# Sinks, masks and row minimum of a windowed attention moved from TensorE into one VectorE pass

### What is the reference?

```python
sink_g = sink.astype(jnp.float32).reshape(N_KV_HEADS, GQA_GROUP)[None, :, :, None, None]
def block(b):                       # 128 queries
    ...
    valid = in_window & (key_pos >= 0) & (key_pos < S)
    s_ctx = jnp.einsum('bqkgd,bnkd->bkgqn', qb, k_c, preferred_element_type=jnp.float32) * scale
    s_loc = jnp.einsum('bqkgd,bnkd->bkgqn', qb, kb, preferred_element_type=jnp.float32) * scale
    s_loc = jnp.where(valid, s_loc, NEG_INF)
    sink_col = jnp.broadcast_to(sink_g, s_ctx.shape[:-1] + (1,))
    p = jax.nn.softmax(jnp.concatenate([s_ctx, s_loc, sink_col], axis=-1), axis=-1).astype(vb.dtype)
    return (jnp.einsum('bkgqn,bnkd->bqkgd', p[..., :L], v_c)
            + jnp.einsum('bkgqn,bnkd->bqkgd', p[..., L:L + band], vb))
# the context queries do the same with s_ctx and the sink alone
```

### Which lines change?

Masks, sinks and minimum become one VectorE pass: it reads the scores in PSUM and a mask row in SBUF, takes mask minus scores, writes that to SBUF, and takes the minimum with minus the sink. ScalarE's exponential works in place on that row, with the scale -1 and the minimum as bias; GpSimd writes minus the sink into the row's last column ahead of it. The sink matmul and the mask matmuls go, and the scores of step n wait for VectorE's pass of step n - 2, not for the exponential. In TensorE's step the values and the turn stand ahead of the scores. In VectorE's step the next query's factor and the laying down stand ahead of the pass.

```diff
-            at = 1024 * (n % 2)
+            local, rest = score_at(n)
...
-            pe.wait_ge(*act_done.at("masks"))
...
             if n >= 2:
-                pe.wait_ge(*act_done.at(("exp", n - 2)))
-            pe.wait_ge(*dve_done.at("sinks"))
-            pe.matmul(PSF[:, at + 510 - nl:at + 512 - nl], PART64, SNK[:, 4 * g + place_of(hh), :], True, True)
+                pe.wait_ge(*dve_done.at(("mx", n - 2)))
             if nl:
-                o = PSF[:, at + 512 - nl:at + 512]
+                o = PSF[:, local:local + nl]
                 pe.matmul(o, w, KHH[:, g, lo * P:hi * P], True, False)
-                pe.matmul(o, w, KLL[:, g, lo * P:hi * P], False, False)
-                a, b = {0: (1, 2), 1: (0, 3), 2: (0, 3), 3: (0, 1)}[blk]
-                m = MROW[:, 0:3 * P] if b == 3 else MROW[:, 2 * P:3 * P] if blk == 0 else MROW[:, 0:P]
-                pe.matmul(o[:, a * P:b * P], IDR[:, :], m, False, True)
-            o = PSF[:, at + 512:at + 768]
+                pe.matmul(o, w, KLL[:, g, lo * P:hi * P], False, True)
+            o = PSF[:, rest:rest + L]
...
             for n in range(NIT + VLAG):
                 g, it, blk, hh = step_of(n)
-                if n < NIT:
-                    pe_scores(pe, n)
                 if n >= 8 and n % 4 == 0:
                     pe_values(pe, n // 4 - 2)
                 if 0 <= n - LAG < NIT:
...
+                if n < NIT:
+                    pe_scores(pe, n)
                 if n < 72 and it < 12:
                     pe_part(pe, g, it)
...
-            if n >= 4:
-                act.wait_ge(*pe_done.at(("pt", n - 4)))
+            act.wait_ge(*pool_done.at(("sink", n)))
             act.wait_ge(*dve_done.at(("mx", n)))
-            act.activation(PM[n % 4][:, 0:258 + nl], score_row(n), ACT.Exp, bias=column(nmx, n),
-                           accum_out=column(sums, n)).then_inc(*act_done.done(("exp", n)))
+            p = prob_row(n, 1)
+            act.activation(p, p, ACT.Exp, bias=column(nmx, n), scale=-1.0, accum_out=column(sums, n)).then_inc(
+                *act_done.done(("exp", n)))
...
+                if n in PART_AT:
+                    dve_part(dve, *PART_AT[n])
+                if 0 <= n - LAG < NIT and has_local(n - LAG):
+                    dve_laid(dve, n - LAG)
                 if n < NIT:
                     dve_max(dve, n)
                 if n and n % 2 == 0 and n <= NIT:
                     dve_rec(dve, n - 2)
                     weigh(dve, dve_done, n - 2)
-                if n in PART_AT:
-                    dve_part(dve, *PART_AT[n])
                 if n >= 9 and n % 4 == 1:
                     dve_fold(dve, n // 4 - 2)
-                if 0 <= n - LAG < NIT and has_local(n - LAG):
-                    dve_laid(dve, n - LAG)
...
         def dve_max(dve, n):
+
+            dve.wait_ge(*act_done.at("masks"))
             dve.wait_ge(*pe_done.at(("ms", n)))
-            dve.reduce_max_negated(column(nmx, n), score_row(n)).then_inc(*dve_done.done(("mx", n)))
+            if n >= 4:
+                dve.wait_ge(*pe_done.at(("pt", n - 4)))
+            dve.tensor_tensor_reduce(prob_row(n), score_row(n), mask_row(n), -1.0, minus_sink(n), ALU.add, ALU.min,
+                                     column(nmx, n)).then_inc(*dve_done.done(("mx", n)))
+
+        def pool_sink(pool, n):
+
+            if n >= 4:
+                pool.wait_ge(*act_done.at(("exp", n - 4)))
+            pool.tensor_copy(PM[n % 4][:, ROW:ROW + 1], minus_sink(n)).then_inc(*pool_done.done(("sink", n)))
```

More of the change, by code:

```diff
@@ L307, in build @@
         PLACE = sb("PLACE", [P, 8], mybir.dt.uint32)
+        wg_at = nc.sbuf_base
         WG = sb("WG", [P, 2, 160], F32R)
@@ L311, in build @@
         VLX = nc.alloc_sbuf_tensor_at("VLX", [P, 3072], F32, offset=vl_at)
+        sb("EXT", [P, 72])
+        ROWS_AT = nc.alloc_sbuf_tensor_at("ROWS_AT", [P, (nc.sbuf_base - wg_at) // 4], F32, offset=wg_at)
         HD = nc.dram_tensor("placed_in", (NQ * P, D), F32, kind="Internal").ap()
@@ L1129, in build @@
         MSK = BF[:, 1024:1280].rearrange("p (a b) -> p a b", a=2)
-        MROW = VL[:, 0:384]
+        MROW = ROWS_AT[:, 0:7 * P]
+        ROW = 5 * P
         KHH, KLL = (BFR[:, a:a + 3072].rearrange("p (g t) -> p g t", g=4) for a in (1280, 4352))
@@ L1134, in build @@
         PKT = BF[:, 8960:11520].rearrange("p (t h q) -> p t h q", t=5, h=4)
-        PM = [VLX[:, 384 + 642 * i:1026 + 642 * i] for i in range(4)]
+        PM = [ROWS_AT[:, 7 * P + (ROW + 1) * i:7 * P + (ROW + 1) * (i + 1)] for i in range(4)]
         OP = [[Pair(a, 2, S), Pair(a + 2048, 2, L)] for a in (12288, 12288, 12288, 0)]
@@ L1148, in build @@
         QS = [x.rearrange("p (r t) -> p r t", r=2) for x in QS]
-        sinkp, never, QN8 = sm(16), SM[:, 720:736], SM[:, 736:737]
+        sinkn, QN8 = sm(16), SM[:, 736:737]
         nmx, sums, rec = (SM[:, c:c + 24] for c in range(640, 712, 24))
-        PART64, SNK = WG[:, 0, 0:P], WG[:, 1, 0:32].rearrange("p (h z) -> p h z", z=2)
-        SNKF = WG[:, 1, 0:32].bitcast(F32).rearrange("p (h z) -> p h z", z=2)
         NIT = 96
@@ L1445, in step_of, with score_at, mask_row, prob_row @@
             return g, it, it // 4, it % 4
+        def score_at(n):
+            blk = step_of(n)[2]
+            nl, at = span(blk)[2], 1024 * (n % 2)
+            return (at + 256, at) if blk == 3 else (at + 512 - nl, at + 512)
         def score_row(n):
-            nl, at = span(step_of(n)[2])[2], 1024 * (n % 2)
-            return PSF[:, at + 510 - nl:at + 768]
+            a = min(score_at(n))
+            return PSF[:, a:a + span(step_of(n)[2])[2] + L]
+        def mask_row(n):
+            blk = step_of(n)[2]
+            a = (3, 2, 2, 0, 0, 0)[blk] * P
+            return MROW[:, a:a + span(blk)[2] + L]
+        def prob_row(n, sink=0):
+            return PM[n % 4][:, ROW - span(step_of(n)[2])[2] - L:ROW + sink]
+        def minus_sink(n):
+            g, it, blk, hh = step_of(n)
+            return sinkn[:, 4 * g + place_of(hh):4 * g + place_of(hh) + 1]
         def column(x, n):
@@ L1488, in pe_turn @@
             lo, hi, nl = span(blk)
-            p = PM[n % 4][:, 2:]
+            p = prob_row(n)
+            local, rest = (x - min(score_at(n)) for x in score_at(n))
             pe.wait_ge(*(pool_done if n % 2 else dve_done).at(("p", n)))
@@ L1493, in pe_turn @@
             for c in range(2):
-                t = pe.transpose(PS[:, 7, c * P:c * P + P], p[:, nl + c * P:nl + c * P + P], IDT[:, :])
+                t = pe.transpose(PS[:, 7, c * P:c * P + P], p[:, rest + c * P:rest + c * P + P], IDT[:, :])
             t.then_inc(*pe_done.done(("tc", n), *(() if nl else [("pt", n)])))
@@ L1499, in pe_turn @@
                 for c in range(hi - lo):
-                    t = pe.transpose(PS[:, 4, c * P:c * P + P], p[:, c * P:c * P + P], IDT[:, :])
+                    t = pe.transpose(PS[:, 4, c * P:c * P + P], p[:, local + c * P:local + c * P + P], IDT[:, :])
                 t.then_inc(*pe_done.done(("tl", n), ("pt", n)))
@@ L1630, in act_att @@
             act.wait_ge(*const_in["c_a"].at("c_l0"))
-            act.activation(MROW[:, 0:P], MSK[:, 0, :], ACT.Copy).then_inc(*act_done.done())
-            act.activation(MROW[:, P:2 * P], IDT[:, :], ACT.Copy, scale=0.0).then_inc(*act_done.done())
-            act.activation(MROW[:, 2 * P:3 * P], MSK[:, 1, :], ACT.Copy).then_inc(*act_done.done("masks"))
             act.wait_ge(*dve_done.at("sides"))
-            act.activation(PART64, SM[:, 960:1088], ACT.Copy).then_inc(*act_done.done())
-            act.activation(SNK[:, :, 1], never, ACT.Copy).then_inc(*act_done.done())
-            act.activation(SNK[:, :, 0], sinkp, ACT.Copy).then_inc(*act_done.done("sinks"))
+            act.activation(MROW[:, 2 * P:3 * P], MSK[:, 0, :], ACT.Copy).then_inc(*act_done.done())
+            act.activation(MROW[:, 4 * P:5 * P], MSK[:, 1, :], ACT.Copy).then_inc(*act_done.done("masks"))
             def values(tl):
@@ L1694, in act_exp @@
             g, it, blk, hh = step_of(n)
-            nl = span(blk)[2]
-            if n >= 4:
-                act.wait_ge(*pe_done.at(("pt", n - 4)))
+            act.wait_ge(*pool_done.at(("sink", n)))
             act.wait_ge(*dve_done.at(("mx", n)))
-            act.activation(PM[n % 4][:, 0:258 + nl], score_row(n), ACT.Exp, bias=column(nmx, n),
-                           accum_out=column(sums, n)).then_inc(*act_done.done(("exp", n)))
+            p = prob_row(n, 1)
+            act.activation(p, p, ACT.Exp, bias=column(nmx, n), scale=-1.0, accum_out=column(sums, n)).then_inc(
+                *act_done.done(("exp", n)))
         def act_laid(act, n):
@@ L1741, in dve_att @@
             sink = pc("sink", 0, 16).rearrange("p (g a b) -> p g b a", g=4, a=2)
-            dve.tensor_copy(sinkp.rearrange("p (g b a) -> p g b a", g=4, a=2), sink).then_inc(*dve_done.done())
-            dve.memset(SM[:, 960:1088], 1.0 / 64).then_inc(*dve_done.done())
-            dve.memset(never, -1e30).then_inc(*dve_done.done())
```

(13 more changed lines are left out.)

### Where does the old version spend its time?

How to read it: one execution, slowest core, us unless ns; L and a number is a source line. 1 busy time by engine, 2 the same in 40 slices (tenths; PEclk the granted TensorE clock), 3 DMA queues, 4 the chain that set the end, 5 groups by cost and what they waited for, 6 DMA issues and landing times.

```text
span 2978.3 us, 41952 instructions
## 1 busy us (share of the span) xinstructions
PE 2829.7 (95%) x15990; PEld 2172.4 (73%) x15990; DVE 1653.7 (56%) x2778; ACT 1251.1 (42%) x2144; POOL 1100.2 (37%) x666
## 2 busy tenths in 40 slices
PE   7999988999999999999999999999999989989997
PEld 4877768999999889898878887784673348556533
DVE  3555657877787633435331112756565666557665
ACT  5555545333334433333342222435335653444465
POOL 3665521000000534435355455477540027764101
PEclk9999999999999999999999999999999989999998
DMA  6101413344343111212133322220358843124795
GB/s 252 43 22 59 165 68 103 128 131 142 128 149 106 57 59 62 71 43 88 40 127 98 99 94 94 67 85 22 114 212 352 339 146 99 43 71 185 271 398 201
DMA packets 95479, 374.95 MB, mean 126 GB/s; under 512 B 10480, under 2 KB 13040, under 8 KB 86192
## 3 DMA queue, kind: packets, MB, share of 16 engines
q1 hardware_dynamic: 78144, 311.76, 29.6%
q10 hardware_dynamic: 12528, 43.73, 3.8%
q0 software_dynamic: 4608, 16.78, 1.5%
HBM read 556.77 MB, written 29.36 MB: 197 GB/s over the span
## 4 chain that ended last, share of the span: by engine, by line
PE 80%; DVE 7%; POOL 4%; DMA 3%; ACT 3%; issue 2%; SPq 0%; DVEq 0%; POOLq 0%; ACTq 0%
PE PS L132 74%; PE PS L135 4%; PE PS L138 2%; DMA ALL<-in_moe 2%; DVE SCR L153 1%; POOL RTX L153 1%; DVE XF L159 1%; DMA BF<-in_ada 1%; ACT RT L144 1%; ACT SCR L144 1%; POOL XF L156 1%; DVE SM L153 1%; DVE RTX L150 1%; POOL RT L153 0%; DVE SCR L159 0%
## 5 line engine op out<-in xcount | busy, mean ns | idle before, releaser
L132 PE MATMUL PS<-RT,WH 128*128 128x512 f32 (+2 forms) x4672 | 1311.4, 372 | 40.3 <-POOL WL L153 11.3
L132 PEld LDWEIGHTS PS<-RT,WH 128*128 128x128 f32 x4672 | 848.8, 189 | 214.3 <-issue 21.1
L153 POOL TENSOR_TENSOR WL<-RAW,WH 128x1024 fp32r<-128x1024 f32 (+1 forms) x224 | 540.6, 2417 | 1023.4 <-ACT WH L144 1023.4
L132 PE MATMUL PS<-RT,WL 128*128 128x512 f32 (+2 forms) x2336 | 816.3, 370 | 0.0
L144 ACT ACTIVATE WH<-RAW 128x1024 fp32r<-128x1024 f32 (+1 forms) x330 | 299.0, 911 | 522.8 <-PE PS L132 440.1
L132 PEld LDWEIGHTS PS<-RT,WL 128*128 128x128 f32 x2336 | 422.2, 190 | 58.2
L132 PE MATMUL PS<-RTX,SCR 128*32 128x512 f32 x1176 | 282.9, 613 | 7.9 <-DMA RTX<-placed_out,PLACE 7.9
L132 PE MATMUL PS<-ALL,SCR 128*32 x576 | 264.6, 603 | 17.3 <-DVE SCR L153 13.0
L159 DVE SCALAR_TENSOR_TENSOR XF<-PS,SM,XF 128x512 f32<-128x512 f32 x240 | 154.2, 659 | 212.3 <-PE PS L132 212.2
L153 DVE TENSOR_TENSOR SCR<-PS,SCR 128x384 f32<-128x384 f32 (+2 forms) x146 | 82.7, 568 | 250.8 <-PE PS L132 236.4
L144 ACT ACTIVATE SCR<-PS 128x512 f32<-128x512 f32 (+2 forms) x288 | 147.0, 529 | 157.2 <-PE PS L132 121.4
(11 more groups left out here) (315 smaller groups left out, 4626.0 us busy)
## 6 DMA issues: line engine op xcount, KB each, us to landing
ALL<-in_moe SPq DMA_DIRECT2D x100, 2048.0 KB, 7.9
ALL<-in_moe SPq DMA_DIRECT2D x100, 1024.0 KB, 14.8
RAW<-in_ff SPq DMA_DIRECT2D x132, 256.0 KB, 3.1
RAW<-in_ff SPq DMA_DIRECT2D x66, 512.0 KB, 3.5
BF<-in_ada SPq DMA_DIRECT2D x64, 512.0 KB, 4.2
RAW<-in_ret SPq DMA_DIRECT2D x64, 512.0 KB, 3.2
RTX<-in_ada SPq DMA_DIRECT2D x30, 512.0 KB, 7.3
RAW<-in_win SPq DMA_DIRECT2D x28, 512.0 KB, 3.4
```

What stands on the lines that cost most here:

```text
L132: return NOTHING if self.e is None else self.e.matmul(o, w, x, start=first, stop=last)
L153: return NOTHING if self.e is None else self.e.tensor_tensor(*a)
```

### How long did it take before?

| | |
|---|---|
| median of three executions | 2973.85 us (2972.3 to 2984.0) |
| the profiled execution's own time | 2980.16 us |
| its span | 2978.3 us |
| TensorE matmul busy | 2829.7 us (95%) |
| VectorE busy | 1653.7 us (56%) |
| ScalarE busy | 1251.1 us (42%) |
| GpSimd busy | 1100.2 us (37%) |
| chain that ended last | PE 80%, DVE 7%, POOL 4%, DMA 3%, ACT 3% |

### Faster or slower?

About level: a run takes 0.39% more time than it did.

The change made the kernel slower. Its median is 2991.9 us against 2982.4 us for the kernel before in the same series, a ratio of 1.0039 with a 95% interval of 1.0029 to 1.0048. I had predicted 2955 us and faster. The profiled execution after took 2995.35 us, with a span of 2992.9 us.

A forecast was written before the change was run, and what follows sets the result against it. TensorE was taken to bound the kernel around the change. Matmuls removed (17 us) plus longer sink matmuls (5) less gain kept back (3) gave about 19 us, so 2955 us, range 2938 to 2973 us.

The forecast's parts named there:

- TensorE sets the pace: Around the change in the attention steps: TensorE busy 73.20 of 75 us and 53.99 of 60 us, VectorE under 60%.
- taking out two matmuls a step saves 17 to 22 us: Scores on TensorE, 96 steps: sink 0.10 us, wide mask 0.18, 128-column mask 0.06; 17.3 us, perhaps 5 us more.
- The longer sink matmuls: Sink matmuls on TensorE: mean 232 ns against 170 ns in the step read; 5 us more if they stop TensorE.
- Little is added on the path: VectorE's minimum, also writing to SBUF: 0.1 to 0.2 us a step allowed, held by its idle time in most stretches.
- steps with little other TensorE work may keep 3 to 5 us: In such attention steps, VectorE and the wait for weighed rows may keep 3 to 5 us of the gain.
- Scores that wait for the pass and not for the exponential: Scores on TensorE: waiting for VectorE's pass shortens the hold on the two score buffers; no size given.
- The strongest way to the other side: Turns ahead of scores: TensorE may await GpSimd's weighed row, 0.6 us in 48 steps, 29 us; no chance of its own.
- GpSimd's 96 one-column copies: Added work on GpSimd: it gets 96 one-column copies; no time was given for them.

### Why was the prediction wrong?

The kernel became 9.5 us slower where about 19 us faster was forecast. The main cause of the measured outcome is the new order on TensorE in the 24 steps that have no projection behind their scores. There the scores became the last work of a step, so TensorE had nothing left to do while VectorE and ScalarE worked on them, and the next step began with work that waits for their results. These steps took 75.5 us instead of 56.9 us. The new order alone, with the sink and mask matmuls still on TensorE, made them 79.5 us and the kernel 0.63% slower (0.43% to 0.82%). The largest single part is that of the modulation matmuls, which the new order also moved from behind the scores to ahead of them: with these alone put back behind the scores, twelve of these steps fell from 42.2 to 36.0 us and the kernel was as long as before (ratio 1.0002, 0.9987 to 1.0017).

Two limits go with that. The old order is no cure: with VectorE's new pass kept and both engines' old order put back, the kernel took 3015.0 us, 1.17% more than before (0.90% to 1.44%), since the pass then waits for a turn that stands behind the scores. And the run with the order alone moved VectorE's list too; VectorE's share was not tried by itself. No variant came out measurably faster than the kernel before.

- **TensorE sets the pace, and taking out two matmuls a step saves 17 to 22 us.** The saving was right in size where TensorE has work to fill the step. From step 24 to 72 it was busy for 148.64 us with the new order and the two matmuls, and for 138.97 us with the new order and the pass in their place, both at a granted clock of 1.00: 0.20 us a step, against the 0.18 to 0.23 us a step of the sum. As time these steps gained 7.3 us by it; of the 10.6 us that they gained in all, 3.3 us came with the order alone. (The longer sink matmuls were put at 5 us; 62 ns in 96 steps is 6 us, and no run shows that part by itself.) But I took the pace for TensorE's everywhere. In one stretch it had been busy for 73.2 of 75 us, in an earlier one for only 54.0 of 60 us, and I treated both alike.
- **Little is added on the path; steps with little other TensorE work may keep 3 to 5 us.** This is the step that failed. They lost 18.6 us, more than the 10.6 us gained from step 24 to 72 (14.7 against 8.4 us if the stretches are timed from values to values). I priced the pass on VectorE, which came out as allowed (0.97 against 0.83 us), and gave the order no price of its own. For steps 72 to 84, from pass to pass, the windows of busy time (us, busy us and instructions of TensorE, weight loads, VectorE, ScalarE, GpSimd, then granted clock, DMA share, GB/s) of the kernels before, after and with the modulation matmuls put back read:

```profile
328.83:358.84 30.01, 28.47 (x280) 20.96 (x278) 19.46 (x39) 17.67 (x44) 19.17 (x10) 1.00 0.59 223
```

```profile
327.40:369.59 42.19, 30.06 (x270) 21.97 (x271) 18.63 (x50) 18.09 (x44) 20.88 (x24) 0.92 0.59 225
```

```profile
328.25:364.25 36.00, 26.43 (x270) 19.50 (x271) 20.50 (x51) 18.40 (x44) 20.77 (x24) 1.00 0.58 223
```

  TensorE's idle time goes from 1.5 us to 12.1 us and no other engine becomes busy in its place: no engine bounds this stretch after the change, a chain across engines does. The granted clock has a part in it. Of the 6.2 us that the modulation matmuls gave back, 3.6 us is busy time of 270 matmuls in both kernels (30.06 against 26.43 us, at 0.92 and 1.00), and 2.6 us is idle time. The Trainium skill, in "Perfetto Trace Analysis", section "Roofline", says that low matmul and low memory use together mean a kernel bound by stalls and dependencies. The trace agrees as to TensorE, busy for 30.06 of 42.19 us; the DMA share was not low, at 0.59, but no higher than before.
- **Scores that wait for the pass and not for the exponential hold the score buffers for a shorter time.** True of that wait, but it was not the last one. With the turn (the transposes of a weighed row) ahead of the scores, the scores wait through the turn for ScalarE's laying down of the row before, its copy from PSUM to SBUF, and that stands on ScalarE behind the same exponential. Waits of TensorE between 104 and 412 us (total us, times, longest), before and then after:

```profile
PE PS L138 <- ACT BF L144: 4.9, 7, 1.9
```

```profile
PE PS L138 <- ACT BF L144: 15.1, 9, 3.1
...
PE PS L132 <- ACT RTX L144: 4.8, 3, 2.4
```

  The first is the turn that waits for the laying down, the last the values that wait for the copied modulation row. Giving the turned rows two places in these steps took 3.6 us off them (33.3 to 30.7 and 42.2 to 41.2 us). In steps 12 to 24, which have no modulation matmuls, it was the only edit that shortened the stretch however it is timed (33.6 to 30.8 us from values to values), so there the place of the turn has a part of its own.
- **The strongest way to the other side, TensorE waiting for GpSimd's weighed rows at turns that stand ahead of the scores, at 2984 us.** The place was right and the engine was not: none of TensorE's listed waits after the change is for GpSimd's weighing (L156), the turns waited for ScalarE. Its 29 us of waits, less the gain, came to 10 us above the forecast's base, close to the 9.5 us measured; that is luck, since neither the wait nor the count of steps was the one that happened. The sum looked only at the turn, and not at what stands in ScalarE's order ahead of the laying down, nor at the modulation matmuls, which had moved ahead of the scores as well.
- **GpSimd's 96 one-column copies are small.** Small they are, 0.19 us each, but the first four stand behind other GpSimd work: the first exponential started at 110.5 us, after 8.21 us of waiting for them, where it had started at 107.4 us. Little of this reached TensorE: up to the values of step 12 the kernel lost 0.3 us.

A part of the miss of 2955 us is not the change at all. The forecast was taken from a median of three, 2973.85 us, and the kernel before measured 2982.4 us in the longer series; the same 19 us would have ended at 2963 us.

The stretches account for 8.6 us between the first and the last pass of the profiled executions. The medians differ by 9.5 us and the profiled executions by 15.2 us; executions of the kernel before lie up to 16 us apart, and what the profiles differ by behind the attention was not traced to the change. Over all seven changed kernels, though, the time from the first to the last pass lies above that of the kernel before by what the ratios say to within 3 us (8.6 us against 11.6 us here, 19.0 against 18.8 us for the order alone), so the stretches, of one execution each, do tell the larger effects. The 11.6 us that stay lost in the two stretches when only the turn is ahead of the scores (68.5 against 56.9 us) are not settled either: the laying down behind the exponential is part of it, the granted clock is lower there (0.80 against 0.93 in steps 12 to 24, 0.95 against 1.00 in steps 72 to 84), and the rest was not isolated.

### What carries over to other kernels?

In a loop where one engine feeds a chain across others, the order inside a step decides what covers that chain. Put the work that starts the chain ahead of independent work (here it paid for the modulation matmuls, and not measurably for the values), and look for the steps that have no independent work, since the average busy share hides them. When a pass that only read begins to write a buffer, it takes over that buffer's wait; price the wait in the order where it will stand. In this kernel the gain of the pass and the cost of the order could not be had apart: the order alone cost 0.63%, the pass in the old order 1.17%, both together 0.39%. A sum over saved instructions holds only for the steps in which that engine ends last. When a change moves work across the points between which stretches are timed, time them between a second kind of point too before a gain or a loss is put down to a stretch.

### What did the runs show of the hardware that I had not expected?

- A short wait of TensorE can cost more than its length. In the changed kernel it stood idle for 2.36 us until 364.32 us at a granted clock of 1.00; the clock was then 0.62 between 364 and 366 us, 0.52 between 366 and 368 us, near the lower of its two levels, 1.2 and 2.4 GHz, and 1.00 again from 368 us. The group of 20 value matmuls that fell into this took 4.07 us. With the modulation matmuls put back it had 0.60 us of idle time ahead, a granted clock of 1.00, and took 2.38 us. Not every wait did this: after 2.38 us of idle time until 355.38 us the clock stayed at 1.00. In an earlier stretch, 160 to 170 us, the granted clock was 0.66 after the change against 0.83 before.
- The pass that writes 640 columns and takes their minimum costs 0.88 us and then 0.08 us for a separate accumulator read, against 0.83 us for a maximum over 642 columns that writes no row: reading a mask and writing the row out added 0.06 us to VectorE's pass itself. The Trainium skill, in "VectorE: DVE Perf Modes", section "Two Vector instructions with no wait between them", counts an operation with an accumulator output as two instructions; the trace agrees, with 96 passes and 96 reads of 83 ns.
